# Norm scales moved behind the projections, stream splits moved from GpSimd to VectorE, convolutions one per block, attention interleaved with its query projections

### Which function is being tuned?

```python
def rms_norm(x, gain):
    y = x * rsqrt(mean(x * x, axis=-1) + NORM_EPS)
    return y * gain

# layer 0: gated DeltaNet heads (A) beside RWKV-7 heads (B); layer 1: HGRN2 (C)
x = x + mixer(rms_norm(x, g_mix))                        # (512, 1024)
x = x + xattn(rms_norm(x, g_xat), rms_norm(mem, g_mem))  # mem (256, 1024)
x = x + hmoe(rms_norm(x, g_ffn))                         # top 2 of 16 experts
...
# A: q, k, v after a causal convolution of width 4 over time, then silu; q and k are l2-normalized per head
qkv = silu(causal_short_conv(p_a[..., :3 * A_WIDTH], conv_w))
# cross-attention, 4 heads of 256
q = h @ wq
scores = einsum('bthd,bmhd->bhtm', q, k) * XA_HEAD_DIM ** -0.5
o = einsum('bhtm,bmhd->bthd', softmax(scores), v) @ wo
```

### Which lines change?

- For the norms ahead of four split projections (layer 0's mixer, layer 1's mixer, both query projections), the stream is split as x times the gain, without the reciprocal root. The root is multiplied in when a bank is drained, by VectorE, which now drains both halves of a block.
- `x_lo` is computed by VectorE everywhere, no longer by GpSimd. The weights' low parts stay on GpSimd, except for single blocks.
- The loads at the start have another order, x comes in four pieces, and TensorE projects the first block before it sums the squares. Layer 1's mixer projects its first block before the last piece of its norm's sum.
- The DeltaNet preparation begins after 2 blocks, not 8, with one convolution for each block.
- Query blocks, scores, softmax and outputs of the heads are interleaved, with two buffers for the turned probabilities.
- The MoE's semaphores are merged, which changes no order, and layer 1's first blocks are loaded and split later.

```diff
+        rstd = sb("rstd", [P, T])[:, :]
...
-            nc.scalar.activation(work[:, 9, 0:n], work[:, 8, 0:n], ACT.Exp, scale=-0.5).then_inc(S("norm_rstd"), 1)
+            nc.scalar.activation(rstd[:, 0:n], work[:, 8, 0:n], ACT.Exp, scale=-0.5).then_inc(S("norm_rstd"), 1)
...
+        def high_part_act(act, b):
+            act.wait_ge(S(f"weights{b % RING}"), (b // RING + 1) * 16)
+            nc.scalar.activation(w_hi[b % RING][:, :], ring[:, b % RING, :], ACT.Copy).then_inc(S("w_high"), 1)
...
+        def low_part(dve, b):
+            dve.wait_ge(S("w_high"), BEFORE[b] + 1)
...
-        def split_stream_act(act, k, norm):
+        def split_stream_act(act, k, gain, ready=None):
 
             for t in range(DT):
-                act.wait_ge(S("norm_done"), DT * norm + t + 1)
-                nc.scalar.activation(x_hi[:, t, :], hT[:, t, :], ACT.Copy).then_inc(S("x_high"), 1)
-
-        def split_stream_pool(pool, k):
+                if ready:
+                    ready(t)
+                nc.scalar.activation(x_hi[:, t, :], xT[:, t, :], ACT.Copy, scale=gain[:, t:t + 1]).then_inc(S("x_high"), 1)
+
+        def split_stream_dve(dve, k, gain):
 
             for t in range(DT):
-                pool.wait_ge(S("x_high"), DT * k + t + 1)
-                if k == 0:
-                    pool.wait_ge(S("a_db"), t + 1)
-                nc.gpsimd.tensor_tensor(x_lo[:, t, :], hT[:, t, :], x_hi[:, t, :], ALU.subtract).then_inc(S("x_split"), 1)
+                dve.wait_ge(S("x_high"), DT * k + t + 1)
+                nc.vector.scalar_tensor_tensor(out=x_lo[:, t, :], in0=xT[:, t, :], scalar=gain[:, t:t + 1], in1=x_hi[:, t, :],
+                                               op0=ALU.mult, op1=ALU.subtract).then_inc(S("x_split"), 1)
...
+        def drain_scaled(dve, k, first, count, base):
+
+            dve.wait_ge(S("norm_rstd"), k + 1)
+            dve.wait_ge(S("tile_free0"), 2 + first)
+
+            def write(h, i, b, bk):
+                return nc.vector.tensor_tensor(tile_at(proj, base, i, b, h, first), bk[:, :], rstd, ALU.mult)
+            drain(dve, first, count, [0, 1], write)
...
-        N_A, N_IN = 8, 15
+        N_A, N_IN = 2, 15
...
         def delta_prep_dve(dve, step):
-            dve.wait_ge(S("tile_free0"), 2 + N_A)
-            dve.wait_ge(S("tile_free1"), 2 + N_A)
             for i in range(N_IN - N_A):
-                for j in (2 * i, 2 * i + 1):
-                    if j >= 12:
-                        continue
-                    cv, p = W[j % 2], proj[:, j, :]
-                    if j >= 2:
-                        dve.wait_ge(S("a_silu"), j - 1)
-                    step(nc.vector.tensor_scalar(cv, p, pc("conv", 4 * j + 3), None, ALU.mult))
+                if 2 <= i < 10:
+                    j = i - 2
+                    p = proj[:, j, :]
+                    dve.wait_ge(S("head_rstd"), j + 1)
+                    nc.vector.scalar_tensor_tensor(out=p, in0=p, scalar=(P ** -0.5 if j < 4 else 1.0), in1=W[6 + j % 2],
+                                                   op0=ALU.mult, op1=ALU.mult).then_inc(S("a_unit"), 1)
+                if i < 12:
+                    cv, p = W[i % 2], proj[:, i, :]
+                    for half in range(2):
+                        dve.wait_ge(S(f"tile_free{half}"), 2 + i // 2 + 1)
+                    if i >= 2:
+                        dve.wait_ge(S("a_silu"), i - 1)
+                    step(nc.vector.tensor_scalar(cv, p, pc("conv", 4 * i + 3), None, ALU.mult))
                     for s in range(1, 4):
-                        ins = nc.vector.scalar_tensor_tensor(out=cv[:, s:T], in0=p[:, 0:T - s], scalar=pc("conv", 4 * j + 3 - s),
+                        ins = nc.vector.scalar_tensor_tensor(out=cv[:, s:T], in0=p[:, 0:T - s], scalar=pc("conv", 4 * i + 3 - s),
                                                              in1=cv[:, s:T], op0=ALU.mult, op1=ALU.add)
                         if s < 3:
                             step(ins)
                     ins.then_inc(S("a_conv"), 1)
...
+                drain_scaled(dve, 0, N_A + i, 1, 2 * (N_A + i))
...
+                if i < 12:
+                    act.wait_ge(S("a_conv"), i + 1)
+                    nc.scalar.activation(proj[:, i, :], W[i % 2], ACT.Silu).then_inc(S("a_silu"), 1)
+                if 8 <= i < 12:
+                    for half in range(2):
+                        act.wait_ge(S(f"tile_free{half}"), 2 + 8)
+                    step(nc.scalar.activation(proj[:, 4 + i, :], proj[:, 4 + i, :], ACT.Silu))
+                if i < 8:
+                    if i >= 2:
+                        act.wait_ge(S("head_summed"), i - 1)
+                    act.wait_ge(S("a_silu"), i + 1)
+                    nc.scalar.activation(W[2 + i % 2], proj[:, i, :], ACT.Square).then_inc(S("head_squared"), 1)
+                if 1 <= i < 9:
+                    j = i - 1
                     act.preload_act_table_set(LN_EXP)
-                    delta_exps_act(act, step, 0)
-                for j in pair(i - 1):
-                    if j >= 2:
-                        act.wait_ge(S("head_summed"), j - 1)
-                    act.wait_ge(S("a_silu"), j + 1)
-                    nc.scalar.activation(W[2 + j % 2], proj[:, j, :], ACT.Square).then_inc(S("head_squared"), 1)
-                if pair(i - 2):
-                    act.preload_act_table_set(LN_EXP)
-                for j in pair(i - 2):
                     act.wait_ge(S("head_summed"), j + 1)
                     step(nc.scalar.activation(W[(4, 9)[j % 2]], bank[4 + j % 2][:, :], ACT.Ln, bias=eps6))
-                for j in pair(i - 2):
                     if j >= 2:
                         act.wait_ge(S("a_unit"), j - 1)
                     nc.scalar.activation(W[6 + j % 2], W[(4, 9)[j % 2]], ACT.Exp, scale=-0.5).then_inc(S("head_rstd"), 1)
                     act.wait_ge(S("head_rstd"), j + 1)
-                drain_copies("act", act, N_A + i, 1, 0, proj, 2 * (N_A + i), T)
+            act.preload_act_table_set(LN_EXP)
+            delta_exps_act(act, step, 0)
...
+                if i < 8:
+                    pe.wait_ge(S("head_squared"), i + 1)
+                    if i >= 2:
+                        pe.wait_ge(S("head_rstd"), i - 1)
+                    nc.tensor.matmul(bank[4 + i % 2][:, :], ones, W[2 + i % 2], start=True, stop=True).then_inc(S("head_summed"), 1)
...
+            queries(0)
+            queries(1)
+            for x in range(2):
+                maxima(x)
+                probabilities(x)
+                queries(x + 2)
+            maxima(2)
+            turned(0)
+            probabilities(2)
+            maxima(3)
+            turned(1)
+            probabilities(3)
+            turned(2)
+            split_out(0)
+            turned(3)
+            for x in range(1, XH):
+                split_out(x)
...
+            def turn(x):
+                pe.wait_ge(S("x_probs"), XH * L + x + 1)
+                if x == 0:
+                    for half in range(2):
+                        pe.wait_ge(S(f"tile_free{half}"), 2 + fq + XH)
+                else:
+                    pe.wait_ge(S("x_pt"), XH * L + x)
                 for m in range(2):
                     for t in range(CH):
                         mm = nc.tensor.transpose(bank[m][:, t * P:t * P + P], PX[x % 2][:, t, m * P:m * P + P], ident)
                 mm.then_inc(S("x_turned"), 1)
-                pe.wait_ge(S("x_pt"), n + 1)
-                if x > 0:
-                    pe.wait_ge(S("x_o"), n)
+
+            def out(x):
+                pe.wait_ge(S("x_pt"), XH * L + x + 1)
+                if x == XH - 1:
+                    pe.wait_ge(S("x_o"), XH * L + 2)
                 for d in range(2):
                     for m in range(2):
-                        mm = nc.tensor.matmul(bank[2 + d][:, :], proj[:, 8 + 2 * x + m, d * P:d * P + P], PXT[m],
+                        mm = nc.tensor.matmul(out_bank(x)[d][:, :], proj[:, 8 + 2 * x + m, d * P:d * P + P], PXT[x % 2][m],
                                               start=(m == 0), stop=(m == 1))
                 mm.then_inc(S("x_out"), 1)
-            pe.wait_ge(S("x_o"), XH * (L + 1))
+
+            queries(0)
+            queries(1)
+            scores(0)
+            queries(2)
+            scores(1)
+            queries(3)
+            scores(2)
+            turn(0)
+            scores(3)
+            turn(1)
+            out(0)
+            turn(2)
+            out(1)
+            turn(3)
+            out(2)
+            out(3)
+            pe.wait_ge(S("x_o"), XH * L + 1)
...
+            sp.dma_start(par[:, :], par_d).then_inc(S("par_in"), 16)
+            fetch(0, 0)
+            for t in range(0, DT, 2):
+                sp.dma_start(xT[:, t:t + 2, :], x_d[t * P:(t + 2) * P, :].rearrange("(k p) t -> p k t", p=P)).then_inc(
+                    S(f"x_in{t // 2}"), 16)
+            fetch(0, 1)
+            sp.dma_start(con[:, :], con_d).then_inc(S("con_in"), 16)
...
+            sp.wait_ge(S("m_got2"), 32)
```

(144 more changed lines are left out.)

135 lines of the change are left out of this document (53 added, 82 removed).

### What did one profiled run look like?

The page is one execution under the profiler, slowest core; times in us unless marked ns, Lnnn a source line. Parts: engine busy times, 40 slices in busy tenths (PEclk is TensorE's granted clock), DMA queues, the critical chain, the costliest instruction groups (busy, mean ns, idle before and its releaser), DMA issues.

```text
span 2014.7 us, 21092 instructions
## 1 busy us (share of the span) xinstructions
PE 1731.2 (86%) x7868; PEld 1224.8 (61%) x7868; DVE 821.5 (41%) x1279; ACT 507.8 (25%) x893; POOL 517.8 (26%) x332
## 2 busy tenths in 40 slices
PE   6997987699989989884999489989979898849995
PEld 3875776388854776552544368868864675525443
DVE  2166685644442032231222331669980322312223
ACT  2034434544321111210000210544441113100002
POOL 3432341144300033201000244446740332010001
PEclk9998888799988999996999699999999999969997
DMA  4321700000001432008999512221102320079994
GB/s 173 103 85 63 256 17 1 0 1 1 1 1 63 146 126 83 1 0 306 365 371 353 187 42 104 83 83 43 51 34 94 125 84 0 1 304 365 366 361 146
DMA packets 43720, 251.39 MB, mean 125 GB/s; under 512 B 3968, under 2 KB 8576, under 8 KB 26112
## 3 DMA queue, kind: packets, MB, share of 16 engines
q1 hardware_dynamic: 31344, 204.29, 27.7%
q0 software_dynamic: 7696, 29.36, 4.0%
q10 hardware_dynamic: 4608, 16.78, 2.0%
HBM read 207.94 MB, written 40.89 MB: 124 GB/s over the span
## 4 chain that ended last, share of the span: by engine, by line
PE 72%; DVE 13%; ACT 5%; issue 4%; DMA 3%; POOL 3%; DVEq 0%; SPq 0%; ACTq 0%; POOLq 0%
PE banks L1823 11%; PE banks L275 7%; PE banks L276 7%; PE banks L277 7%; PE banks L219 7%; PE banks L1833 5%; PE banks L343 3%; DVE work L466 3%; PE banks L362 2%; PE banks L216 2%; PE banks L178 2%; PE banks L1840 2%; PE banks L1560 1%; PE banks L351 1%; PE banks L1429 1%
## 5 line engine op out<-in xcount | busy, mean ns | idle before, releaser
L275 PE MATMUL banks<-x_hi,w_hi 128*128 128x512 f32 x752 | 302.1, 402 | 22.4 <-DVE w_lo L233 10.2
L276 PE MATMUL banks<-x_lo,w_hi 128*128 128x512 f32 x752 | 296.0, 394 | 0.0
L277 PE MATMUL banks<-x_hi,w_lo 128*128 128x512 f32 x752 | 295.6, 393 | 0.0
L245 POOL TENSOR_TENSOR w_lo<-ring,w_hi 128x2048 fp32r<-128x2048 f32 x42 | 197.4, 4699 | 288.7 <-DVE w_hi L239 288.7
L1823 PE MATMUL banks<-ring,proj 128*128 128x512 f32 x512 | 227.0, 596 | 0.0
L275 PEld LDWEIGHTS banks<-x_hi,w_hi 128*128 128x128 f32 x752 | 143.5, 191 | 62.2 <-issue 19.8
L261 POOL TENSOR_TENSOR x_lo<-hT,x_hi 128x512 fp32r<-128x512 f32 x48 | 71.3, 1516 | 365.0 <-ACT x_hi L253 267.6
L276 PEld LDWEIGHTS banks<-x_lo,w_hi 128*128 128x128 f32 x752 | 143.6, 191 | 31.3 <-issue 2.1
L1823 PEld LDWEIGHTS banks<-ring,proj 128*128 128x128 f32 x512 | 95.2, 191 | 109.5 <-issue 107.4
L277 PEld LDWEIGHTS banks<-x_hi,w_lo 128*128 128x128 f32 x752 | 143.3, 190 | 30.3
L312 DVE COPY proj<-banks 128x512 f32 (+3 forms) x49 | 31.2, 636 | 308.6 <-PE banks L277 267.0
(11 more groups left out here) (407 smaller groups left out, 2890.4 us busy)
## 6 DMA issues: line engine op xcount, KB each, us to landing
ring<-in_wst SPq DMA_DIRECT2D x71, 1024.0 KB, 4.8
ring<-in_moe SPq DMA_DIRECT2D x32, 2048.0 KB, 9.7
ring<-in_moe SPq DMA_DIRECT2D x32, 1024.0 KB, 11.5
proj<-sorted_rows SPq DMA_DIRECT2D x32, 512.0 KB, 4.4
sorted_rows<-proj ACTq DMA_DIRECT2D x32, 512.0 KB, 9.3
sorted_rows<-con POOLq DMA_DIRECT2D x1, 12288.0 KB, 54.5
xT<-in_x SPq DMA_DIRECT2D x1, 2048.0 KB, 9.9
out_x<-hT SPq DMA_DIRECT2D x8, 256.0 KB, 2.2
```

Of the source, the lines that this page charges most:

```text
L245: nc.gpsimd.tensor_tensor(w_lo[b % RING][:, :], ring[:, b % RING, :], w_hi[b % RING][:, :], ALU.subtract).then_inc(S("w_split"), 1)
L275: nc.tensor.matmul(bk[:, :], wh[:, t, sl], x_hi[:, t, :], start=(t == 0), stop=False)
L276: nc.tensor.matmul(bk[:, :], wh[:, t, sl], x_lo[:, t, :], start=False, stop=False)
L277: mm = nc.tensor.matmul(bk[:, :], wl[:, t, sl], x_hi[:, t, :], start=False, stop=(t == DT - 1))
```

### How fast was the old version?

| quantity | value |
|---|---|
| time, median of 3 runs | 2018.92 us (2018.7 to 2018.99) |
| time of the profiled execution | 2016.92 us |
| its span in the profile | 2014.7 us |
| mean granted TensorE clock | 0.929 of full speed |
| TensorE busy | 1731.2 us (86%) |
| VectorE busy | 821.5 us (41%) |
| GpSimd busy | 517.8 us (26%) |
| ScalarE busy | 507.8 us (25%) |
| TensorE's share of the chain that ended last | 72% |

### What was predicted before the run?

The prediction took TensorE as mostly the bound where the change acts, the gain being time in which it starves. 20 + 36 + 9 = 65 us off 2019 gave 1954 us, range 1935 to 1980.

### What happened to the run time?

Faster: a run takes 4.3% less time than it did.

The changed kernel took 1933.43 us (median of 4 runs, 1928.85 to 1937.52) beside 2018.95 us for the kernel before on the same chip. The ratio is 0.9572 with a 95% interval of 0.9546 to 0.9599: 85.5 us, or 4.3%, less time. The profiled execution took 1931.03 us.

The account below looks back on a forecast made before the run.

Parts of the forecast that it names:

- layer 0's input projection: Layer 0's projection ahead of the DeltaNet heads: TensorE starves less, 15 us, or 20 us with the start.
- the attentions: Both layers' cross-attentions: interleaving puts waits for maxima, exponentials and copies under matmuls, 18 us a layer, 36 in all.
- Layer 1's start: Layer 1's mixer: VectorE makes x_lo in 0.8 us a tile, not 1.6, and the block skips the norm wait: 9 us.
- The convolutions: Layer 0's last 7 blocks: one convolution a block leaves VectorE some 2 us over TensorE's block for eight blocks; gain 15 us.
- the strongest case against the forecast: VectorE becomes the pace, a 5 us step in 13 layer 0 blocks and every softmax; ends near 2030 us; slower 0.02.
- The start: Layer 0's start: block 0 fills the load time from about 13 us instead of 35; only some 5 us remain.

### Why was the prediction right in its direction and too small in its size?

**The main cause.** The largest part of the 85.5 us is that the attention's matmuls now run among the query blocks and under the softmax of other heads. With the old order of the attention (and its one pair of output banks) put back alone, the kernel took 1978.55 us instead of 1933.43: 45 us. Net of what the rest of the change costs there, the two attention stretches are 36.2 us shorter. The second part is one convolution a block: with pairs of convolutions from the eighth block on, put back alone, it took 1958.08 us, 24.7 us more. The third, 18 us, is at the end of layer 0's experts and the start of layer 1.

**The forecast.** It was 1954 us with a range of 1935 to 1980, from 20 us in layer 0's input projection, 36 in the attentions and 9 in layer 1's mixer. Measured were 27.3, 36.2 and 17.9 us in these stretches, and 4.1 us of small gains elsewhere that no term stood for. The time fell 1.6 us below the range; the four executions ran from 1928.85 to 1937.52 us. Two terms were too small, by 7.3 and 8.9 us, and the small gains had no term.

**Layer 1's start, 9 us forecast, 17.9 measured: the step that failed most.** The term priced the low part of the stream at 0.8 us a tile instead of 1.6, and the block that no longer waits for the norm. It read only what happens after the last residual sum. There the kernel gained 6.3 us: 4.5 from that sum to the first matmul (8.1 to 3.6 us) and 1.8 behind it. The stream's split on GpSimd, put back alone, made the stretch 4.6 us longer. With the first two weight blocks loaded and split early again, the part behind that sum was 10.9 us shorter than before, not 6.3, so the terms that the forecast did price were about right. What it put at nothing, without a reason, is the part ahead of that sum. The other 11.7 us came there, at the experts' end, which the forecast passed over because the change there looks like bookkeeping: one wait that holds back two weight loads, and a split moved from VectorE's idle time to a place where it is on the path. This is the timeline of the kernel before at that point (start us, length us, engine, line):

```profile
1120.04 13.96 SPq L1965 DMA_DIRECT2D ring<-in_wst  x4
1120.09 0.34 ACTq L1768 DMA_DIRECT2D sorted_rows<-proj  x1
...
1128.84 2.42 POOL L1901 DMA_INDIRECT proj<-sorted_rows,smalli  x1 [0.30 <-issue]
1129.92 1.22 DVE L239 CAST w_hi<-ring 128x2048 fp32r<-128x2048 f32 x1
1131.17 2.29 DVE L233 TENSOR_TENSOR w_lo<-ring,w_hi 128x2048 fp32r<-128x2048 f32 x1
1131.56 2.71 POOL L1901 DMA_INDIRECT proj<-sorted_rows,smalli  x1 [0.30 <-issue]
...
1138.60 1.15 ACT L1775 ACTIVATE proj<-proj,small 128x1024 f32<-128x1024 f32 x1 [16.63 <-DMA proj<-sorted_rows,smalli]
```

The weights' loads were issued together with the last expert store, for which the gathers wait, and VectorE split those weights while GpSimd issued the gathers. The first mixing came 18.5 us after the store; in the changed kernel it comes after 9.2. Letting the loads go early again brought 4.6 us back, and loads and VectorE's split together 8.2. Up to the last residual sum, loads and split together brought 10.0 of the 11.7 us back; the other 1.7 stay open. The late split costs 4.6 us of it behind that sum, where the first block now waits for its weights.

**The convolutions, 15 us forecast, 19.8 measured by the blocks' times, and 24.7 when put back alone.** Of the blocks of 48 matmuls, numbers 2 to 7 took 7.7 us longer than before and 8 to 14 took 27.5 us less. The direction and the mechanism held: VectorE set the pace with a convolution step that waits for GpSimd's subtraction. The price of the new pace was wrong. The forecast laid VectorE's 10.5 us and ScalarE's silu and square end to end and had TensorE wait some 2 us more than its own work in each of eight blocks. The trace has 97.3 us for these eight blocks, 12.2 each: 10.9 of matmuls, 0.86 for the sum of a head's squares, which TensorE must do anyway, and 0.4 of waiting. That is 1.3 us over the matmuls instead of 2, some 5 us less in the eight blocks, which is what the term lacked. TensorE's waits for the sum's input fell from 14.4 us (the first two lines) to 2.3 (the last):

```profile
PE banks L550 <- ACT work L527: 11.7, 3, 5.4
PE banks L550 <- ACT work L518: 2.7, 1, 2.7
...
PE banks L567 <- ACT work L530: 2.3, 3, 1.0
```

(us in total, times, longest). TensorE has the next block's banks free while VectorE is still busy with the last one. So VectorE's and ScalarE's time counts only where it exceeds TensorE's 11.8 us by more than that slack; this reading fits the waits, and no run isolates it. With the wait for GpSimd taken away altogether, by computing the weights' low parts on VectorE, the 13 blocks took 156.6 us instead of 158.4, and TensorE was busy without a gap from 51 to 122 us. VectorE's waits of 2.7 to 4.4 us, one in each of 12 blocks, thus cost some 2 us in all, where the strongest case against the forecast had priced them at 65.

**The start, 5 us forecast, 7.5 measured** at the end of block 1. With the convolutions in pairs, only 2.5 us of it were left at the first inversion; VectorE's second drain, 0.7 us a block, fits the loss.

**The attention, 36 us forecast, 36.2 measured**, 19.6 in layer 0 and 16.6 in layer 1. The net agrees, and in part by luck, since it is the difference of two terms of which the forecast had one. The order is worth 46.7 us in the two stretches, and with the old order put back they took 3.9 and 6.6 us longer than before the change. So the rest of the change costs that much there, of which the drains and output splits on VectorE are the likely part, and the forecast took it as free. The slow matmuls that follow a wait, eight in 6.75 us at a granted clock of 0.54 where 3.70 us is the time at 1.00, were in the forecast too, which set the whole stretch against TensorE's time at full clock.

### What carries over to other kernels?

When engines take turns, a wait is worth only what the bounding engine waits for: the same wait of VectorE for GpSimd stood on the path when it came with two convolutions to a block (16.8 us a block where TensorE needed 10.9), and cost almost nothing with one. Work of several heads placed under one another's softmax paid more than anything done to the single steps, and it also kept TensorE's granted clock at 1.00, where the old order had 0.84. Look for prefetches and side work that start at the same moment as a latency chain, here loads and a split beside the last store and the gathers: moving them a few microseconds later, though that puts them on the path, was worth 5.4 us net.

### What did the runs show of the hardware?

VectorE and GpSimd stop each other in both directions. A scalar-tensor-tensor of 0.76 us took 4.98 us beside GpSimd's subtraction of 4.77 us, and a tensor-scalar of 0.48 us took 4.83 us in another block. In the other direction, GpSimd's gathers took 2.43 and 2.72 us instead of 0.94 beside VectorE's casts and subtractions. The gather of 2.72 us, from 1083.17 to 1085.89, began after the last cast had ended (1082.75), with only the subtraction for the weights' low part (1082.78 to 1085.07) beside it. The Trainium skill's "SBUF — State Buffer", section "Who interferes with whom", infers that a tensor-tensor instruction doesn't hold up GpSimd's writing of DMA descriptors. For an indirect gather this trace shows a delay beside one, and it decides. By the same section a two-input VectorE instruction does exclude GpSimd's reads of SBUF; the gather's indices lie there, but which part of the gather waited no run shows.

Weight loads of 1 MB each, queued at the moment of a 512 KB store, delayed what waited for the store: GpSimd's first gather came 7.3 us after it instead of 2.9.

Eight 128x512 matmuls took 6.75 us, at a granted clock of 0.54, soon after TensorE had idled for 3.4 us at a softmax, and 3.70 us at 1.00 further on in the same attention. In the kernel before, eight of these took 6.70 us at 0.55, and a later eight 3.70 us at 1.00.
